# Fifteen pairs of expert pieces multiplied by Strassen's seven block products

## What was changed

Two neighbouring pieces s and s+1 are taken as a 2 x 2 problem: blocks a11, a21 (piece s) and a12, a22 (piece s+1) of weights, two blocks of tokens each, against two blocks of 512 columns from either piece. For 15 pairs (s = 4, 12, ..., 116) seven block products in the Winograd form replace eight. Four of the seven accumulate in four more PSUM banks (`mixed`) over all pairs and are added to the output once, at the end (`gathered`). VectorE makes the sums of weight blocks (`sums`) and of column blocks (`pair_sums`); ScalarE and VectorE split these sums (`sums_high`, `sums_low`, `mixed_high`, `mixed_low`). The final copies from PSUM become additions, all four on VectorE.

```diff
+        PAIRS = range(4, 117, 8)
+        Sx = Mem(nc, SE_at, SE_at + 2048)("Sx", [128, 4, 128])
+        Sw = Mem(nc, EB_at, EB_at + 5120)("Sw", [128, 2, 5, 128], F32R)
+        Tx = Mem(nc, hA_at, x_at)("Tx", [128, 4, 512])
+        Tw = Mem(nc, x_at, x_at + 16384)("Tw", [128, 2, 4, 512], F32R)
+        def first(c): return c in PAIRS
+        def second(c): return c - 1 in PAIRS
+        def w_cols(c):
+            return slice(0, 128) if first(c) or second(c) else slice(0, 256)
...
+            def pair_direct(s):
+                i1, i2 = AT["ev"] + s, AT["ev"] + s + 1
+                (h1, l1), (h2, l2) = whl(i1), whl(i2)
...
+                pe.wait_ge(*low(i1))
+                pe.wait_ge("W", s)
+                pe.mm3(mixed[1][:, :], a11, (h1[:, 0:512], l1[:, 0:512]), s == PAIRS[0], s == PAIRS[-1]).then_inc("w_used", i1)
+                pe.wait_ge(*low(i2))
+                pe.wait_ge("W", s + 1)
+                pe.mm3(bo[0, 0][:, :], a12, (h2[:, 0:512], l2[:, 0:512]), False, False)
+                pe.wait_ge("Sw_l", s)
+                pe.mm3(bo[0, 1][:, :], sw(3), (h2[:, 512:1024], l2[:, 512:1024]), False, False).then_inc("w_used", i2)
+            def pair_mixed(s):
+                pe.wait_ge("Tw_l", (s, 1))
+                pe.mm3(bo[1, 0][:, :], sw(4), tw(3), False, False)
+                for n, a, b in ((5, 0, 0), (6, 1, 1), (7, 2, 2)):
+                    last = pe.mm3(mixed[n][:, :], sw(a), tw(b), s == PAIRS[0], s == PAIRS[-1])
+                last.then_inc("mixed_used", s)
...
-            for cs_ in (*((c,) for c in range(126)), (126, 127)):
-                apply(cs_)
+            for c in range(126):
+                if first(c):
+                    pair_direct(c)
+                elif not second(c):
+                    apply((c,))
+                if first(c - 4):
+                    pair_mixed(c - 4)
+            apply((126, 127))
...
-                act.act(whl(i)[0], wraw(i), ACT.Copy).then_inc("w_high", i)
+                n = 512 if PIECES[i][0] == "ev" and first(PIECES[i][1]) else PIECES[i][2]
+                act.act(whl(i)[0][:, 0:n], wraw(i)[:, 0:n], ACT.Copy).then_inc("w_high", i)
...
+            def sums_high(s):
+                if s > PAIRS[0]:
+                    act.wait_ge("mixed_used", s - 8)
+                act.act(Sw[:, 0, 4, :], GE[:, s + 1, 128:256], ACT.Copy)
+                act.wait_ge("Sx", s)
+                act.act(Sw[:, 0, 0:4, :], Sx[:, :, :], ACT.Copy).then_inc("Sw_h", s)
+            def mixed_high(s, n):
+                act.wait_ge("Tx", s)
+                act.wait_ge("w_used", AT["eu"] + 127)
+                act.act(Tw[:, 0, 2 * n:2 * n + 2, :], Tx[:, 2 * n:2 * n + 2, :], ACT.Copy).then_inc("Tw_h", (s, n))
...
                 w.past("ev", c)
...
+                if first(c + 2):
+                    sums_high(c + 2)
+                if first(c + 1):
+                    mixed_high(c + 1, 0)
+                if first(c):
+                    mixed_high(c, 1)
...
         def vector(dve):
+            def pair_sums(i):
+                s = PIECES[i][1] - 1
+                r1, r2 = wraw(i - 1), wraw(i)
+                g = lambda t, n: t[:, n * 512:n * 512 + 512]
+                dve.wait_ge(f"raw{(i - 1) % NRAW}", i - 1)
+                t1 = dve.tt(Tx[:, 0, :], g(r1, 1), g(r1, 0), ALU.subtract).own()
+                dve.wait_ge(f"raw{i % NRAW}", i)
+                dve.tt(Tx[:, 2, :], g(r2, 1), g(r1, 1), ALU.subtract).own()
+                dve.after(t1)
+                dve.after(dve.tt(Tx[:, 1, :], g(r2, 1), Tx[:, 0, :], ALU.subtract).own())
+                dve.tt(Tx[:, 3, :], g(r2, 0), Tx[:, 1, :], ALU.subtract).then_inc("Tx", s)
+                dve.wait_ge("w_high", i - 1)
+                h, l = whl(i - 1)
+                dve.tt(g(l, 0), g(r1, 0), g(h, 0).bitcast(F32), ALU.subtract).then_inc("w_low_vec", i - 1)
             def lows(i):
+                if PIECES[i][0] == "ev" and first(PIECES[i][1]):
+                    return
+                if PIECES[i][0] == "ev" and second(PIECES[i][1]):
+                    pair_sums(i)
...
             def weight(c):
                 dve.wait_ge("W_h", c)
-                dve.tt(Wr[:, c % 2, 1, :], GE[:, c, :], Wr[:, c % 2, 0, :].bitcast(F32), ALU.subtract).then_inc("W", c)
+                cs = w_cols(c)
+                dve.tt(Wr[:, c % 2, 1, cs], GE[:, c, cs], Wr[:, c % 2, 0, cs].bitcast(F32), ALU.subtract).then_inc("W", c)
+            def sums(s):
+                a11, a21 = GE[:, s, 0:128], GE[:, s, 128:256]
+                a12, a22 = GE[:, s + 1, 0:128], GE[:, s + 1, 128:256]
+                s1 = dve.tt(Sx[:, 0, :], a21, a22, ALU.add).own()
+                dve.tt(Sx[:, 2, :], a11, a21, ALU.subtract).own()
+                dve.after(s1)
+                dve.after(dve.tt(Sx[:, 1, :], Sx[:, 0, :], a11, ALU.subtract).own())
+                dve.tt(Sx[:, 3, :], a12, Sx[:, 1, :], ALU.subtract).then_inc("Sx", s)
+            def sums_low(s):
+                dve.wait_ge("Sw_h", s)
+                dve.tt(Sw[:, 1, 4, :], GE[:, s + 1, 128:256], Sw[:, 0, 4, :].bitcast(F32), ALU.subtract)
+                dve.tt(Sw[:, 1, 0:4, :], Sx[:, :, :], Sw[:, 0, 0:4, :].bitcast(F32), ALU.subtract).then_inc("Sw_l", s)
+            def mixed_low(s, n):
+                dve.wait_ge("Tw_h", (s, n))
+                ns = slice(2 * n, 2 * n + 2)
+                dve.tt(Tw[:, 1, ns, :], Tx[:, ns, :], Tw[:, 0, ns, :].bitcast(F32), ALU.subtract).then_inc("Tw_l", (s, n))
...
             for c in range(128):
                 if c + 2 < 128:
                     weight(c + 2)
+                if first(c + 3):
+                    sums(c + 3)
                 w.past("ev", c)
...
+                if first(c + 2):
+                    sums_low(c + 2)
+                if first(c):
+                    mixed_low(c, 0)
+                if second(c):
+                    mixed_low(c - 1, 1)
+            gathered()
+            for n, (tb, g) in ((0, (0, 0)), (2, (0, 1)), (1, (1, 0)), (3, (1, 1))):
+                dve.wait_ge(*(("w_used", AT["ev"] + 127) if (tb, g) == (1, 1) else ("bo_ps", (tb, g))))
+                dve.tt(o_fin[:, tb, g * 512:g * 512 + 512], dve.ps("bo", (tb, g))[:, :], Tx[:, n, :], ALU.add).then_inc("fin_v", (tb, g))
```

More of the change, by code:

```diff
@@ L448, in build @@
         SE = P.sub()
+        SE_at = SE.at
         sg = SE("sg", [128, 256])
@@ L451, in build @@
         Wr = SE("Wr", [128, 2, 2, 256], F32R)
+        EB_at = SE.at
         EB = SE("EB", [128, 2, 2, 2, 128, 2], F16)
@@ L1307, in apply @@
                             last.then_inc("w_used", i)
+            sw = lambda n: tuple(Sw[:, q, n, :] for q in range(2))
+            tw = lambda n: tuple(Tw[:, q, n, :] for q in range(2))
+            mixed = {}
+            def pair_direct(s):
+                i1, i2 = AT["ev"] + s, AT["ev"] + s + 1
+                (h1, l1), (h2, l2) = whl(i1), whl(i2)
+                if s == PAIRS[0]:
+                    for n in (1, 5, 6, 7):
+                        mixed[n] = pe.bank("mixed", n)
+                a11 = tuple(Wr[:, s % 2, q, 0:128] for q in range(2))
+                a12 = tuple(Wr[:, (s + 1) % 2, q, 0:128] for q in range(2))
+                pe.wait_ge(*low(i1))
[12 more added lines that the diff above has]
+                last.then_inc("mixed_used", s)
             ch = [choose(0), choose(1)]
@@ L1754, in weight @@
                     act.wait_ge("w_used", AT["ev"] + c - 2)
-                act.act(Wr[:, c % 2, 0, :], GE[:, c, :], ACT.Copy).then_inc("W_h", c)
+                act.act(Wr[:, c % 2, 0, w_cols(c)], GE[:, c, w_cols(c)], ACT.Copy).then_inc("W_h", c)
+            def sums_high(s):
[8 more added lines that the diff above has]
+                act.act(Tw[:, 0, 2 * n:2 * n + 2, :], Tx[:, 2 * n:2 * n + 2, :], ACT.Copy).then_inc("Tw_h", (s, n))
             for c in range(128):
@@ L1769, in scalar @@
                 w.past("ev", c)
-            for tb in range(2):
-                act.wait_ge("bo_ps", (tb, 0))
-                act.act(o_fin[:, tb, 0:512], act.ps("bo", (tb, 0))[:, :], ACT.Copy).then_inc("fin_a", tb)
-        def vector(dve):
+                if first(c + 2):
[4 more added lines that the diff above has]
+                    mixed_high(c, 1)
+        def vector(dve):
+            def pair_sums(i):
[12 more added lines that the diff above has]
+                dve.tt(g(l, 0), g(r1, 0), g(h, 0).bitcast(F32), ALU.subtract).then_inc("w_low_vec", i - 1)
             def lows(i):
+                if PIECES[i][0] == "ev" and first(PIECES[i][1]):
+                    return
+                if PIECES[i][0] == "ev" and second(PIECES[i][1]):
+                    pair_sums(i)
                 if low(i)[0] == "w_low_vec":
@@ L2583, in weight, with gathered @@
                 dve.wait_ge("W_h", c)
-                dve.tt(Wr[:, c % 2, 1, :], GE[:, c, :], Wr[:, c % 2, 0, :].bitcast(F32), ALU.subtract).then_inc("W", c)
+                cs = w_cols(c)
[16 more added lines that the diff above has]
```

(20 more changed lines are left out.)

## What the kernel has to compute

```python
def peer_ffn(h, w_pq, sub_keys, expert_u, expert_v):
    def block(hb):
        ...
        gate = jax.nn.softmax(top_s, axis=-1).astype(hb.dtype)
        u = expert_u[idx]
        act = jax.nn.gelu(jnp.einsum('thkd,td->thk', u, hb), approximate=False)
        vv = expert_v[idx]
        return jnp.einsum('thk,thkd->td', gate * act, vv)
    ...
```

## The kernel as it stood

| what | value |
|---|---|
| time before, median of 3 runs | 1470.01 us (1469.47 to 1472.07) |
| time of the profiled execution | 1469.48 us |
| its span | 1467.6 us |
| TensorE matmul busy (PE) | 1430.3 us, 97% |
| VectorE busy (DVE) | 1004.3 us, 68% |
| ScalarE busy (ACT) | 722.2 us, 49% |
| GpSimd busy (POOL) | 205.9 us, 14% |
| chain that ended last | PE 87%, DVE 8%, ACT 2% |

### One profiled run, no edit

One profiled execution on the slowest core, in us unless ns is written; L12 is line 12 of the kernel. 1 busy time (PEld: TensorE's weight loads), 2 busy tenths in 40 slices (PEclk: granted clock), 3 DMA queues, 4 the chain that ended last, 5 costly groups with the idle time before them and its releaser, 6 DMA issues.

```text
span 1467.6 us, 24480 instructions
## 1 busy us (share of the span) xinstructions
PE 1430.3 (97%) x10090; PEld 1281.2 (87%) x10090; DVE 1004.3 (68%) x1823; ACT 722.2 (49%) x1196; POOL 205.9 (14%) x101
## 2 busy tenths in 40 slices
PE   7999999999998989999999999999999999999999
PEld 5897797998887878979999999999998888888887
DVE  5667455665449897653898788999955555555554
ACT  5565453654336535343544555544444444444444
POOL 0037000000000020538784000000000000000000
PEclk9999999999999999999999999999999999999999
DMA  8634443455553510136466655555566666666664
GB/s 320 212 102 143 144 144 105 167 176 199 186 172 124 157 58 3 44 115 184 162 187 201 179 165 155 155 157 157 158 187 186 187 187 188 188 189 189 190 187 130
DMA packets 65614, 236.28 MB, mean 161 GB/s; under 512 B 7520, under 2 KB 7776, under 8 KB 65248
## 3 DMA queue, kind: packets, MB, share of 16 engines
q1 hardware_dynamic: 64208, 231.60, 50.5%
q10 hardware_dynamic: 1296, 3.12, 0.6%
HBM read 233.65 MB, written 1.05 MB: 160 GB/s over the span
## 4 chain that ended last, share of the span: by engine, by line
PE 87%; DVE 8%; ACT 2%; DMA 1%; issue 1%; POOL 0%; ACTq 0%; DVEq 0%
PE ps L133 86%; DVE spl L158 1%; PE ps L142 1%; DMA hx<-in_xT 1%; DVE prep L158 1%; ACT QK L155 1%; DMA dst<-in_dst 1%; ACT spl L155 1%; DVE pm L167 1%; DVE pR L158 1%; DVE hx L158 0%; DVE pm L158 0%; DVE junk L158 0%; ACT xhl L155 0%; DVE ez L167 0%
## 5 line engine op out<-in xcount | busy, mean ns | idle before, releaser
L133 PE MATMUL ps<-xhl,spl 128*128 128x256 f32 x4944 | 607.4, 283 | 4.6 <-DVE spl L158 3.5
L158 DVE TENSOR_TENSOR spl<-raw,spl 128x1024 fp32r<-128x1024 f32 (+2 forms) x371 | 449.2, 1216 | 233.3 <-ACT spl L155 231.6
L133 PEld LDWEIGHTS ps<-xhl,spl 128*128 128x128 f32 x4944 | 592.1, 189 | 8.4 <-issue 7.2
L155 ACT ACTIVATE spl<-raw 128x1024 fp32r<-128x1024 f32 (+2 forms) x436 | 455.0, 1046 | 272.7 <-PE ps L133 262.7
L133 PE MATMUL ps<-spl,Wr 128*128 128x512 f32 x1536 | 358.5, 395 | 0.0
L133 PEld LDWEIGHTS ps<-spl,Wr 128*128 128x128 f32 x1536 | 288.3, 188 | 69.9
L158 POOL TENSOR_TENSOR spl<-raw,spl 128x1024 fp32r<-128x1024 f32 x65 | 165.2, 2552 | 83.9 <-ACT spl L155 83.6
L155 ACT ACTIVATE Wr<-GE 128x256 fp32r<-128x256 f32 x128 | 53.6, 419 | 180.5 <-PE ps L133 180.5
L155 ACT ACTIVATE GE<-ps 128x256 f32<-128x256 f32 (+27 forms) x177 | 54.6, 325 | 112.0 <-DVE GE L167 108.0
L158 DVE TENSOR_TENSOR Wr<-GE,Wr 128x256 fp32r<-128x256 f32 x128 | 54.3, 424 | 78.5 <-ACT Wr L155 78.5
L133 PE MATMUL ps<-spl,ahl 128*128 128x512 f32 x384 | 90.1, 396 | 0.0
(11 more groups left out here) (343 smaller groups left out, 1110.5 us busy)
## 6 DMA issues: line engine op xcount, KB each, us to landing
raw<-in_eu SPq DMA_DIRECT2D x128, 512.0 KB, 3.6
raw<-in_ev SPq DMA_DIRECT2D x128, 512.0 KB, 3.7
raw<-in_w_up SPq DMA_DIRECT2D x32, 512.0 KB, 3.6
raw<-in_w_down SPq DMA_DIRECT2D x32, 512.0 KB, 3.4
raw<-in_w_in_a SPq DMA_DIRECT2D x16, 512.0 KB, 5.1
raw<-in_w_pq SPq DMA_DIRECT2D x16, 512.0 KB, 3.8
raw<-in_w_rwkv SPq DMA_DIRECT2D x14, 512.0 KB, 3.9
raw<-in_w_in_t SPq DMA_DIRECT2D x8, 512.0 KB, 3.5
```

Source lines behind the costliest of these rows:

```text
L133: return Done(self, self.e and self.e.matmul(out, l, r, start=st, stop=sp))
L155: return Done(self, self.e and self.e.activation(out, a, f, bias=bias, scale=scale, accum_out=acc))
L158: return Done(self, self.e and self.e.tensor_tensor(out, a, b, op))
```

## On the chip

New time over old: 1.0276, so slower.

The changed kernel takes 1510.86 us (median of 4 runs, 1509.31 to 1513.12) against 1470.15 us before: 1.0276 times as long, 95% interval 1.0264 to 1.0289. The profiled execution took 1509.31 us with a span of 1507.5 us, 39.9 us more than before.

The account below looks back on a forecast made before the run. TensorE was taken to set the pace, fed by VectorE in lockstep: per pair 3.8 us of waits less 0.7 saved, 3.1 lost, times 15, 47 us on 1470.15. Forecast 1517 us, 1497 to 1533 in 8 of 10 cases.

Parts of the forecast that it names:

- a wait of 1.6 us: Turn s-2: TensorE finishes s-1 at 2.8 us and waits 1.6 us for the split of s, ready at 4.4.
- 1.8 us of waits for the weights of s+1: After three products on piece s, TensorE waits from 5.1 to 6.9 us for VectorE's weights of s+1.
- 0.4 for the pieces behind it: After the nine direct products, TensorE drains the next pieces as VectorE makes them, among two mixed splits: 0.4 us more.
- these products came too late to cover the wait: The twelve mixed products come only behind piece s+4, too late to cover the waits; no size of its own.
- 3.8 us a pair forecast: TensorE's waits in each of 15 pairs: 3.8 us, less 0.7 saved, so 3.1 lost.
- 47 us net of the products saved: Whole stage: 3.1 us lost per pair, times 15 pairs, gives 47 us.
- the 2.95 of the sum: VectorE, turn s-2: four column sums 2.8 us and about 0.15 for their dependences, ahead of the half split.
- not 0.45: VectorE's weight part was taken to start 0.45 us after ScalarE begins the weights in a turn.
- not 4.4: Turn s-2: VectorE's half split of piece s was to end 4.4 us after the turn's start.
- not under 0.5: Kernel's end: four final additions replace copies of the same size, the last starting after its neighbour; under 0.5 us.
- The other side: VectorE's small operations overlap, the burst hides behind its slack of about 1.1 us per piece: 1460 us; faster 0.07.

## Afterwards

### Why the prediction was right

The kernel became slower because TensorE, which ran without a gap before, now idles twice in each of the 15 pairs of pieces. A pair's 8 pieces take 24.52 us instead of 22.40 although 0.70 us of products are gone, so 2.8 us are lost a pair, 42 us in all, against the 10.5 us of products saved. Two causes carry it: 1.73 of the 2.8 us go with the place of VectorE's added work, 1.09 with the short stretch of nine products.

- **VectorE's sums stand ahead of the split that TensorE needs next.** A turn c is the stretch in which ScalarE and VectorE make the weights of piece c+2 and the split of piece c+3 (its high and low part); a pair is the pieces s and s+1. In turn s-2 four column sums come ahead of the split of piece s, and the low parts of the weight sums ahead of the weights of s+1. With TensorE's old products and VectorE's and ScalarE's changed work the kernel took 1489.64 us and lost 1.25 us a pair, to the wait for the split alone. With all of the changed work and products, but the sums in turn s-4, the split of s in turn s-3 and the splits of the column sums in turns s+1 and s+2, it took 1478.08 us: this wait was gone, and 8 pieces took 22.79 us, 1.73 less than in the changed kernel. So the place of the work is the cause, not its amount. The prediction had this step, as a wait of 1.6 us; the trace shows 1.07.
- **TensorE uses up two pieces in nine products.** It is through with them in 2.1 us, and the split and the weights of the next piece can only be begun as buffers come free. The prediction put 1.8 us of waits for the weights of s+1 and 0.4 for the pieces behind it on VectorE's load. The trace has 1.27 us for the first, and behind it nothing over 0.2 us. But with the sums made for the first pair alone the kernel still took 1478.62 us and lost 1.09 us a pair, most of it one piece later, ahead of the products with s+2. So this part of the loss is there without VectorE's added work, while the prediction laid nearly all of it on that work. With the pair's twelve other products, which use the sums, right behind these nine, and the sums again made for the first pair alone, 0.78 of it came back (1468.31 us). That these products came too late to cover the wait was said in the prediction, and is shown by this run.

**The term that was mis-sized** is the waits: 3.8 us a pair forecast, 2.8 lost, so 47 us net of the products saved became 31.8. The sum added VectorE's instructions at their full durations. The durations were right (0.684 to 0.689 us for 512 columns, 0.28 to 0.29 for 128), but their records overlap: two column sums of 0.684 us take 1.29 us together and not 1.37, and from the first sum to the start of the half split pass 2.54 us (1291.01 to 1293.55), not the 2.95 of the sum. VectorE also starts 0.35 us after ScalarE and not 0.45, as ScalarE rounds half as many weights there (0.31 us instead of 0.42). So the split of s was used 3.83 us after the turn's start (1290.46 to 1294.29) and not 4.4. The Trainium skill, VectorE: DVE Perf Modes, in its section on the TRN2 errata, gives (N + 151) / 0.96 ns for an fp32 sum of two tensors, 691 ns for 512 columns; the trace agrees for a single instruction, with 684 to 689 ns.

**What the prediction did not have** brought the time back toward it: TensorE's granted clock fell in 4 of the 15 pairs (6.1 us), the stage began 1.3 us later, and the end cost 0.7 us and not under 0.5. So 1517 was said and 1510.86 measured, by an excess in the waits and omissions that partly cancel: that the two lie this close is partly luck. The 1.3 us are not a price of the change; they arise before its stage, and the profiled runs of the other versions began it late too (first weights at 1071.5 to 1073.1 us).

**The other side**, that the burst hides behind VectorE's slack and the 10 us survive, came true in none of the runs. Operations did overlap, but with the burst spread out the first cause went, and the kernel still took 1478.08 us. A kernel that makes all the sums, spread out, with the mixed products right behind the direct ones was not tried.

### What to carry to other kernels

A saving of products is a saving only if the stretch with fewer products still lasts longer than its operands take to be made: count, at each buffer that comes free, the chain from release to next use, and set long independent work right behind the short part (shown here with the sums left out). When an engine with free time in the mean gets extra work, put it into turns in which nothing is waited for, and behind what the pacing engine needs next; the same added instructions cost 1.73 us a pair in one place and nothing that can be seen in another (24.52 and 22.79 us for eight pieces; 22.79 without them).

### What the runs showed of the hardware

TensorE's granted clock fell although it only ever waited briefly. In the changed kernel waits of about 1.07 and 1.27 us, with three products between them, stand in every pair. In 4 of 15 pairs the products behind the second wait then ran at the lower of the two levels, 1.2 GHz. Here are those products in a pair where the clock fell (changed kernel, TensorE's timeline):

```profile
1195.41 1.19 PE L133 MATMUL ps<-spl,Wr 128*128 128x512 f32 x3 [1.27 <-DVE Wr L158]
1196.40 1.48 PE L133 MATMUL ps<-spl,Sw 128*128 128x512 f32 x3
1197.68 9.29 PE L133 MATMUL ps<-spl,Wr 128*128 128x512 f32 x36
```

The second group of three begins 1.28 us before the next, 0.43 us a product, where 0.23 is the rule at 2.4 GHz; the granted clock over the 4.8 us around them was 0.69 in the mean. Such a pair took 1.52 us more than its neighbours with the same waits; why it fell in these four and not in the other eleven is not shown. In the runs with one wait a pair (23.65 us) and with the sums left out (22.79 us) the clock did not fall in the profiled executions: it was 1.00 in every 60 us from 1140 to 1440 us, and all periods from the second pair on were alike within 0.08 us. The Trainium skill, TensorE: Matmul & The Clock Gate, in its section on a second failure mode of the gate, tells of a kernel whose TensorE idles briefly between groups of matmuls often enough for the clock to swing between the two levels; the trace agrees in these 4 pairs, with the 1.07 and 1.27 us above.
